# Gate projections as Strassen products ahead of the branch projections

## The diff under test

The gates of a layer are computed before all `Y` blocks and stored in DRAM (`g_keep`), from where a ring of eight buffers loads them again for the merge. The first two gate blocks are projected as before. The other 22 are taken in 11 pairs. A pair is a 2x2 block product (two output blocks by two halves of the input channels, times two halves of the tokens), done as seven products, each of 4 input blocks, three high/low terms and two matmuls of 288 columns. VectorE forms the sums of token quarters once per layer (`token_sums`); GpSimd forms four weight sums per pair and splits seven 128x512 pieces into four slots; VectorE and ScalarE combine the products in PSUM. The late rows are summed between the products, 2 or 3 per pair in layer 0 and 1 in layer 1 (`LATE_STEPS`), with their output in SBUF instead of PSUM. The `Y` blocks then run one after another, still on three banks, and the branches' `y` of the Fourier mix goes through DRAM as well. The diff is cut to its core: the schedule, TensorE's products, GpSimd's pieces and VectorE's sums.

```diff
--- before.py
+++ after.py
-PHASES = ((0, 3, 4, 4, 4, 3, 3, 3), (0, 2, 1, 1, 1, 1, 1, 1))
-SLABS = 3
+SLABS = 2
+
+
+BRANCHES = (0, 2, 1)
+GATE_AT, HALF_AT = (36, 44, 60), (0, 8, 16)
+GATES = [(br, j) for br in BRANCHES for j in range(KD)]
+PAIRS = len(GATES) // 2 - 1
+HALF = T // 2
+SUB = HALF // 2
...
+def product_order():
+
+    order = []
+    for p in range(PAIRS + 1):
+        if p < PAIRS:
+            order += [("P1", p)]
+        if p:
+            order += [("P3", p - 1), ("P4", p - 1)]
+        if p < PAIRS:
+            order += [(name, p) for name in ("P6", "P7", "P2", "P5")]
+    return order
+
+
...
+GROUP = {"P1": 0, "P2": 0, "P6": 1, "P5": 1, "P3": 1, "P7": 2, "P4": 2}
+LATE_STEPS = ([2, 3, 3, 3, 3, 3, 3, 2, 2], [1, 1, 1, 1, 1, 1, 1, 1])
 
 
...
-    for br, gate, half in ((0, 36, 0), (2, 60, 16), (1, 44, 8)):
+    for br, j in GATES[:2]:
+        order += [(("G", br, j), False, GATE_AT[br] + j)]
+    for br in BRANCHES:
         for j in range(KD):
-            order += [(("G", br, j), False, gate + j), (("Y", br, j), True, half + j)]
+            order += [(("Y", br, j), True, HALF_AT[br] + j)]
     order += [(("O", j), False, 68 + j) for j in range(KD)]
     return order
...
+            lower, upper, left, right = slice(0, 4), slice(4, KD), slice(0, HALF), slice(HALF, T)
+            moving = {"P1": (h_hi[:, lower, left], h_lo[:, lower, left]),
+                      "P2": (h_hi[:, upper, left], h_lo[:, upper, left]),
+                      "P3": (h_hi[:, upper, right], h_lo[:, upper, right]),
+                      "P5": (h_hi[:, lower, right], h_lo[:, lower, right]),
+                      "P6": (t2_hi[:, :, :], t2_lo[:, :, :]),
+                      "P7": (t3_hi[:, :, :], t3_lo[:, :, :]),
+                      "P4": (t4_hi[:, :, :], t4_lo[:, :, :])}
+
+            def strassen(l, name, p):
+
+                q = PRODUCT_AT[name, p]
+                slot = piece_slot(l, q)
+                pe.wait_ge(s_split, l * len(PRODUCT_ORDER) + q + 1)
+                if name == "P1" and p >= 2:
+                    pe.wait_ge(s_sum, sum_at(l, "C21", p - 2))
+                if name == "P6":
+                    if p:
+                        pe.wait_ge(s_snap, snap_at(l, "P2", p - 1))
+                    else:
+                        pe.wait_ge(tile_free[0], uses_of[0])
+                        pe.wait_ge(tile_free[1], uses_of[1])
+                        pe.wait_ge(t_lo, l * 4 + 1)
+                if name == "P7":
+                    if p:
+                        pe.wait_ge(s_sum, sum_at(l, "C12", p - 1))
+                    else:
+                        pe.wait_ge(tile_free[2], uses_of[2])
+                        pe.wait_ge(t_lo, l * 4 + 2)
+                if name == "P2":
+                    pe.wait_ge(s_snap, snap_at(l, "P1", p))
+                if name == "P5":
+                    pe.wait_ge(s_sum, sum_at(l, "S16", p))
+                    if p == 0:
+                        pe.wait_ge(t_lo, l * 4 + 3)
+                if name == "P3":
+                    pe.wait_ge(s_sum, sum_at(l, "S165", p))
+                if name == "P4":
+                    pe.wait_ge(s_sum, sum_at(l, "C22", p))
+                    if p == 0:
+                        pe.wait_ge(t_lo, l * 4 + 4)
+                out = group_of(name, p)
+                first = name in ("P1", "P6", "P7")
+                his, los = moving[name]
+                for k in range(4):
+                    for i, (w, r) in enumerate(((w_hi, his), (w_lo, his), (w_hi, los))):
+                        for u in range(2):
+                            mm = pe.matmul(out[:, u, :], piece(w, slot)[:, k, :], r[:, k, u * SUB:(u + 1) * SUB],
+                                           start=first and k == 0 and i == 0, stop=k == 3 and i == 2,
+                                           skip_group_check=not first)
+                mm.then_inc(s_product, 1)
 
...
+                for br, j in GATES[:2]:
+                    project(l, ("G", br, j))
+                pe.wait_ge(c_out, (l + 1) * HEADS * 3)
+                for name, p in PRODUCT_ORDER:
+                    strassen(l, name, p)
+                pe.wait_ge(s_snap, snap_at(l, "P2", PAIRS - 1))
+
                 for order, br in enumerate(BRANCHES):
                     for j in range(KD):
-                        project(l, ("G", br, j))
                         if j == 0:
                             pe.wait_ge(y_lo_s, l * 12 + 4 * (order + 1))
                             pe.wait_ge(y_hi_s, l * 12 + 4 * (order + 1))
-                        project(l, ("Y", br, j), 4, y_hi, y_lo)
-
-
+                        project(l, ("Y", br, j), 4, y_his[order], y_los[order])
+
+
...
+            def stationary(l, name, p):
+
+                q = PRODUCT_AT[name, p]
+                nth, slot = l * len(PRODUCT_ORDER) + q, piece_slot(l, q)
+                raw = pair_raw[p % 2][:, :, :].rearrange("p o (k c) -> p o k c", k=KD)
+                a11, a12, a21, a22 = (raw[:, o, k:k + 4, :] for o in range(2) for k in (0, 4))
+                before = l * PAIRS * 4 + 4 * p
+                if name == "P1":
+                    pool.wait_ge(pair_in[p % 2], 32 * (l * ((PAIRS + 1 - p % 2) // 2) + p // 2 + 1))
+                if name == "P6":
+                    pool.tensor_tensor(pair_sum[:, :, :], a21, a22, ALU.add).then_inc(s_summed, 1)
+                    pool.wait_ge(s_summed, before + 1)
+                    pool.wait_ge(s_split, l * len(PRODUCT_ORDER) + PRODUCT_AT["P1", p] + 1)
+                    pool.tensor_tensor(a21, a11, a21, ALU.subtract).then_inc(s_summed, 1)
+                    pool.wait_ge(s_summed, before + 2)
+                    pool.tensor_tensor(a11, pair_sum[:, :, :], a11, ALU.subtract).then_inc(s_summed, 1)
+                    pool.wait_ge(s_summed, before + 3)
+                if name == "P3":
+                    pool.wait_ge(s_split, l * len(PRODUCT_ORDER) + PRODUCT_AT["P2", p] + 1)
+                    pool.tensor_tensor(a12, a12, a11, ALU.subtract).then_inc(s_summed, 1)
+                    pool.wait_ge(s_summed, before + 4)
+                src = {"P1": a11, "P6": a11, "P7": a21, "P2": a12, "P5": pair_sum[:, :, :], "P3": a12, "P4": a22}[name]
+                if q >= 4:
+                    pool.wait_ge(s_product, nth - 3)
+                else:
+                    br, j = GATES[0 if piece_slot(l, q) // 2 == slot_of(l, PRE - 2) else 1]
+                    pool.wait_ge(*done(l, ("G", br, j), NT - 1))
+                pool.tensor_copy(piece(w_hi, slot), src).then_inc(s_hi_done, 1)
+                pool.wait_ge(s_hi_done, nth + 1)
+                pool.tensor_tensor(piece(w_lo, slot), src, piece(w_hi, slot).bitcast(F32),
+                                   ALU.subtract).then_inc(s_split, 1)
+
...
+            def token_sums(l):
+
+                hi = lambda k, c: h_hi[:, k:k + 4, c:c + HALF].bitcast(F32)
+                lo = lambda k, c: h_lo[:, k:k + 4, c:c + HALF].bitcast(F32)
+                dve.wait_ge(y_out, 16 * (l * 8 + 8))
+                dve.wait_ge(c_fin, (l + 1) * HEADS * 3)
+                dve.tensor_tensor(part3[:, :, :], hi(0, HALF), hi(0, 0), ALU.subtract)
+                dve.tensor_tensor(t3_f[:, :, :], lo(0, HALF), lo(0, 0), ALU.subtract)
+                dve.drain()
+                dve.tensor_tensor(t1_f[:, :, :], part3[:, :, :], t3_f[:, :, :], ALU.add)
+                dve.drain()
+                dve.tensor_tensor(t2_f[:, :, :], hi(4, HALF), t1_f[:, :, :], ALU.subtract)
+                dve.drain()
+                dve.tensor_tensor(t2_f[:, :, :], t2_f[:, :, :], lo(4, HALF), ALU.add).then_inc(t_sum, 1)
+                dve.tensor_tensor(part3[:, :, :], hi(4, HALF), hi(0, HALF), ALU.subtract)
+                dve.tensor_tensor(t3_f[:, :, :], lo(4, HALF), lo(0, HALF), ALU.subtract)
+                dve.drain()
+                dve.tensor_tensor(t3_f[:, :, :], part3[:, :, :], t3_f[:, :, :], ALU.add).then_inc(t_sum, 1)
+                dve.tensor_tensor(t4_f[:, :, :], hi(4, 0), t2_f[:, :, :], ALU.subtract)
+                dve.drain()
+                dve.tensor_tensor(t4_f[:, :, :], t4_f[:, :, :], lo(4, 0), ALU.add).then_inc(t_sum, 1)
+                low = ((t2_lo, t2_f, t2_hi), (t3_lo, t3_f, t3_hi))
+                for i, (dst, whole, top) in enumerate(low):
+                    dve.wait_ge(t_hi, l * 4 + i + 1)
+                    dve.tensor_tensor(dst[:, :, :], whole[:, :, :], top[:, :, :].bitcast(F32),
+                                      ALU.subtract).then_inc(t_lo, 1)
+                dve.wait_ge(t_hi, l * 4 + 3)
+                dve.tensor_tensor(h_lo[:, 0:4, HALF:T], t1_f[:, :, :], hi(0, HALF), ALU.subtract).then_inc(t_lo, 1)
+                dve.wait_ge(cond_sig, l + 1)
+                dve.tensor_tensor(cond_b[:, :, :], cond_b[:, :, :], cond_s[:, :, :], ALU.mult).then_inc(cond_silu, 1)
+                dve.wait_ge(t_hi, l * 4 + 4)
+                dve.tensor_tensor(t4_lo[:, :, :], t4_f[:, :, :], t4_hi[:, :, :].bitcast(F32),
```

(210 more changed lines are left out.)

131 lines of the change are left out of this document (105 added, 26 removed).

## What the kernel has to compute

```python
qa, ffa, fba, ia, za, qb, kb, vb, zb, uc, zc, gts = jnp.split(h @ w_in, split_idx, axis=-1)
...
g = jax.nn.sigmoid(gts).reshape(B, T, N_BRANCH, D_MODEL)
merged = (g[:, :, 0] * (y_a @ w_br_a) + g[:, :, 1] * (y_b @ w_br_b)
          + g[:, :, 2] * (y_c @ w_br_c))
x_new = x + gate[:, None, :] * (merged @ w_out)
```

## Baseline

| | before |
|---|---|
| median of 3 runs | 3087.1 us (3084.08 to 3087.83) |
| span of the profiled execution | 3083.2 us, granted TensorE clock 0.994 |
| PE busy | 3003.7 us (97%) |
| PEld, weight loads | 2917.0 us (95%) |
| DVE (VectorE) | 1436.7 us (47%) |
| ACT (ScalarE) | 1066.7 us (35%) |
| POOL (GpSimd) | 684.6 us (22%) |
| chain that ended last | PE 92% |
| projections' matmuls (L379) in that chain | 69% |

### Its profile

How to read it: one execution, slowest core, us unless ns; L and a number is a source line. 1 busy time by engine, 2 the same in 40 slices (tenths; PEclk the granted TensorE clock), 3 DMA queues, 4 the chain that set the end, 5 groups by cost and what they waited for, 6 DMA issues and landing times.

```text
span 3083.2 us, 43695 instructions
## 1 busy us (share of the span) xinstructions
PE 3003.7 (97%) x18272; PEld 2917.0 (95%) x18272; DVE 1436.7 (47%) x1904; ACT 1066.7 (35%) x2036; POOL 684.6 (22%) x404
## 2 busy tenths in 40 slices
PE   7999999999999999999979999999999999999999
PEld 3999999999999999999979999999999999999999
DVE  5645665666541111266247555765665420113341
ACT  5234345656542110111043344466655330101010
POOL 1211111111111223333322111111111113233332
PEclk9999999999999999999999999999999999999999
DMA  5111111111110112144211111211110201212231
GB/s 218 35 32 39 39 43 55 38 38 46 37 72 26 42 45 72 43 163 161 91 45 31 35 40 39 60 45 39 32 44 31 87 21 43 73 44 76 75 115 74
DMA packets 57747, 183.55 MB, mean 60 GB/s; under 512 B 6992, under 2 KB 14288, under 8 KB 55760
## 3 DMA queue, kind: packets, MB, share of 16 engines
q1 hardware_dynamic: 34320, 114.18, 11.9%
q10 hardware_dynamic: 23232, 66.59, 6.0%
HBM read 151.38 MB, written 20.97 MB: 56 GB/s over the span
## 4 chain that ended last, share of the span: by engine, by line
PE 92%; DVE 2%; ACT 2%; DMA 2%; ACTq 1%; issue 1%; DVEq 0%; SPq 0%
PE ps L379 69%; PE ps L578 4%; PE ps L481 4%; PE ps L555 2%; PE ps L554 2%; PE ps L565 2%; PE ps L515 1%; PE ps L618 1%; PE ps L620 1%; PE ps L538 1%; DVE b_kl L1588 1%; DMA X<-in_x_t 1%; PE ps L497 1%; PE ps L629 1%; PE ps L479 1%; PE ps L628 1%
## 5 line engine op out<-in xcount | busy, mean ns | idle before, releaser
L379 PE MATMUL ps<-h_hi,w_hi 128*128 128x384 f32 x3648 | 1237.9, 339 | 26.2 <-DVE h_lo L1406 14.0
L379 PE MATMUL ps<-h_hi,w_lo 128*128 128x384 f32 x3648 | 1221.2, 335 | 0.0
L379 PE MATMUL ps<-h_lo,w_hi 128*128 128x384 f32 x3648 | 1221.0, 335 | 0.0
L736 POOL CAST w_hi<-w_raw 128x1024 fp32r<-128x1024 f32 x200 | 202.1, 1011 | 2357.0 <-PE ps L379 2346.2
L379 PEld LDWEIGHTS ps<-h_hi,w_hi 128*128 128x128 f32 x3648 | 686.4, 188 | 32.6 <-issue 28.9
L379 PEld LDWEIGHTS ps<-h_hi,w_lo 128*128 128x128 f32 x3648 | 686.3, 188 | 1.2 <-issue 0.3
L379 PEld LDWEIGHTS ps<-h_lo,w_hi 128*128 128x128 f32 x3648 | 685.7, 188 | 0.0
L738 POOL TENSOR_TENSOR w_lo<-w_raw,w_hi 128x1024 fp32r<-128x1024 f32 x200 | 482.4, 2412 | 16.0
L1181 ACT ACTIVATE m_g<-ps 128x384 f32<-128x384 f32 x144 | 70.7, 492 | 759.5 <-PE ps L379 738.9
L1610 DVE TENSOR_REDUCE stat<-ps 128x1 f32<-128x1152 f32 (+1 forms) x144 | 178.0, 1236 | 190.1 <-PE ps L555 189.3
L1731 DVE TENSOR_TENSOR m_p<-ps,m_g 128x384 f32<-128x384 f32 x96 | 53.5, 557 | 369.2 <-PE ps L379 369.2
(11 more groups left out here) (231 smaller groups left out, 3548.4 us busy)
## 6 DMA issues: line engine op xcount, KB each, us to landing
w_raw<-in_w_full SPq DMA_DIRECT2D x152, 512.0 KB, 3.5
ada_late<-in_ada_late ACTq DMA_DIRECT2D x32, 512.0 KB, 3.6
w_raw<-in_w_half SPq DMA_DIRECT2D x48, 256.0 KB, 2.6
ada_group<-in_ada_first SPq DMA_DIRECT2D x8, 1024.0 KB, 16.4
X<-in_x_t SPq DMA_DIRECT2D x8, 576.0 KB, 17.9
y_keep<-a_y ACTq DMA_DIRECT2D x8, 576.0 KB, 2.8
y_keep<-b_z ACTq DMA_DIRECT2D x8, 576.0 KB, 2.8
X<-y_keep ACTq DMA_DIRECT2D x2, 2304.0 KB, 12.7
```

The lines of the kernel that those rows point to most:

```text
L379: mm = pe.matmul(ps[:, bank, 0:TILE], w[:, slot, k, :], r[:, k, cols_of(t)], start=(k == 0 and i == 0), stop=(k == kt - 1 and i == 2))
L736: pool.tensor_copy(w_hi[:, slot, 0:kt, :], raw).then_inc(w_hi_done, 1)
```

## Forecast, written ahead of the run

The prediction took TensorE to bound the stretch, with GpSimd deciding whether the saving is reached. Its terms, -56 + 40 + 24 + 12 us minus what GpSimd prepares ahead, gave about +15 us: 3101 us, range 3060 to 3135.

## Measured

New time over old: 1.0024, so close to no change.

The changed kernel takes 3094.2 us, the kernel before 3086.4 us (medians of 13 runs each): ratio 1.0024, 95% interval 1.0017 to 1.0031. It is slower by about 8 us.

The account below looks back on a forecast made before the run.

Parts of the forecast that it names:

- A 288-column matmul takes 133 ns, and 28 us per layer are saved.: TensorE's gate-block pairs: seven products take 22.4 us instead of 25.0, saving 2.6 us per pair, 56 us in all.
- VectorE operations with two SBUF operands hold GpSimd off, and the late sums make GpSimd the slower engine in layer 0, for 40 us.: Layer 0's pairs: late sums add 62 us to GpSimd, eating the layer's 28 us and about 12 more; layer 1 fits.
- the forecast's 241 us for nine pairs: Layer 0's nine pairs holding the late rows: GpSimd needs about 241 us where TensorE needs 202.
- The token sums delay the first P6 by about 12 us per layer.: Start of each layer's products: eleven VectorE operations, 2.7 us each, alternate with GpSimd; P6 waits; 24 us in all.
- The branches' splits cost the `Y` blocks about 3 us, four times.: `Y` blocks: without gates between, a branch's splits delay their merging, 12 us in all.
- what GpSimd prepares ahead: GpSimd's advance work: a deduction of unstated size, taken from the summed terms to reach about +15 us.
- The faster outcome that the forecast allowed for: GpSimd and VectorE collide less and token sums hide behind plain gate blocks: most of 56 us stays; faster had chance 0.32.

## Afterwards

### Why the prediction was right: slower by less than forecast

The forecast was 3101 us, slower; measured were 3094.2 us, slower by 8 us instead of 15. The main cause of the outcome: the shorter matmuls are worth 55.6 us, and the sums that the change puts on VectorE cost TensorE about 50 of them. The late sums do so by holding GpSimd off, the token sums by keeping TensorE waiting for the operand of the second product, P6, and by what follows that wait. With the late sums cut to 8 of 1,024 columns and the token sums left out, the kernel took 3044.2 us. About 13 us more go among the `Y` blocks.

- *A 288-column matmul takes 133 ns, and 28 us per layer are saved.* Right. In layer 1, 1,608 of them took 214.67 us, 133.5 ns each, so the saving is 11 x (24.95 - 22.4) = 28 us per layer. The about 13 ns beside the columns' own time (160 ns for 384 columns, 120 ns for 288) stayed the same.
- *VectorE operations with two SBUF operands hold GpSimd off, and the late sums make GpSimd the slower engine in layer 0, for 40 us.* Right in mechanism, but this term of the sum was mis-sized: about 17 us instead of 40. With the late sums cut to 8 columns the kernel took 3076.8 us. A pair took 24.4 us, not the 26.8 that the forecast's 241 us for nine pairs make. GpSimd's own operations come to 18.9 us instead of 19.9 (seven splits of 1.92 us, four sums of 1.37 us: no gap stands between a subtraction and the next cast). And a late sum costs GpSimd about 0.92 us ((24.4 - 18.9) / 6), not its whole 1.29 us, because part of the time VectorE is the one that waits: its late sums took 1.94 us on average instead of 1.29. That it is the second SBUF operand and not VectorE's time is shown by plain sums over the same columns of one operand: GpSimd's subtractions stayed at 1.29 us, and the kernel took 3077.5 us. The Trainium skill has the rule ("SBUF — State Buffer", section "SBUF: two separate sides"): a VectorE operation with two SBUF inputs and a GpSimd operation that reads SBUF take one shared port pair as an exclusive lock for the whole instruction. The trace agrees with that rule: both engines' operations stretch by a part of the other's (GpSimd's from 1.29 to 2.16 us, VectorE's late sums to 2.12 us), and beside a VectorE operation with one operand in PSUM GpSimd's cast keeps 0.61 us.
- *The token sums delay the first P6 by about 12 us per layer.* Right in mechanism, and the cost too small: without them the kernel took 3057.7 us, 36.5 us less, 18 per layer. The wait itself was forecast well: TensorE waited 10.4 us for P6's operand (`t2b`). What the forecast put at nothing is the about 8 us per layer behind that wait. In the products behind it in layer 1 the granted clock was 0.70, TensorE then waited 1.3 us for ScalarE's copy of P1, and GpSimd, held off by the sums, was late with the next pieces. How much of the 36 us until `t2b` comes from taking turns with GpSimd can only be estimated from the trace: beside an idle GpSimd such an operation took 2.6 us, eleven would be 29 us, so about 7 us do, and the rest is VectorE's own time. With GpSimd's weight sums left out the wait was 7.6 us.
- *The branches' splits cost the `Y` blocks about 3 us, four times.* The sum is right: the `Y` blocks took 156 us per layer, 6.3 us more than 864 x 173.3 ns, 12.6 us in all. No run took the splits away, so that they are the cause is read from the trace alone, not shown by a run. TensorE waits there 4.4 us per layer for VectorE's multiplications, which free the three banks, and in the chain the splits (`y_lo`, `yx_lo`) stand right before. Most of the remaining 1.9 us goes with a lower clock: it was 0.81 for the 8 us behind the longer of the two waits.
- *The sum.* The forecast's terms add up to +20; it took 5 us off for what GpSimd prepares ahead, without a working, and no run shows that term. With the measured sizes -55.6 + 17 + 36 + 13 is +10; measured are +8. The two errors in the middle (23 us too much, 12 too little) partly cancelled, so it was luck that the forecast came out nearer than its terms were. The two causes also overlap a little: taken away together they gave 50.0 us, singly 17.4 and 36.5. The faster outcome that the forecast allowed for, about 3055 us if both costs stay small, did not come; the kernel comes near it without the token sums (3057.7 us) and passes it with both taken away (3044.2 us).

Two views of the changed kernel show the point on the `Y` blocks. The first is what TensorE waits for among them in layer 0 (us in total, times, longest), the second the chain at the split for the second branch (start us, us, what):

```profile
PE ps L490 <- DVE m_p L2080: 3.0, 1, 3.0
PE ps L490 <- DVE merged L2080: 1.4, 1, 1.4
```

```profile
1337.54 1.41 DVE y_lo L1967 x2
1338.95 2.24 issue
1341.19 2.62 DVE y_lo L1967 x2
1344.42 43.94 PE ps L490 x252
```

### What to carry to other kernels

An algorithm that trades matmul columns for element-wise sums is paid on the engines that form the sums: here 55.6 us of TensorE's time were bought with work that left GpSimd at 18.9 us of a 22.4 us period, and about 8 us of VectorE's late sums per pair beside it were enough to make it the slower one (24.4 us per pair). Before work is moved beside a busy GpSimd, count VectorE's operations that read two SBUF operands there. Plain sums about as long, with one operand in SBUF, cost nothing that can be seen: 3077.5 us, beside 3076.8 us with almost no late sums. And a one-time preparation (the token sums) has to be hidden by other matmuls as long as itself: 25 us of plain gate blocks did not cover the 36 us until VectorE had the operand of P6. Its order counts too: of the eleven operations up to that operand it needs only the first five and the last, and the five between them, for other products, took 17.1 us in layer 0, more than TensorE's wait. No run tried the shorter order.

### What the runs showed of the hardware

The granted clock fell in the 10.4 us in which TensorE waited for the token sums, and stayed low behind them. The stretch before that wait in layer 1, the wait, and the one behind it (stretch, us, then busy time of PE, PEld, DVE, ACT and POOL, granted clock, DMA share, GB/s):

```profile
2562.00:2566.00 4.00, 3.69 (x27) 3.46 (x26) 3.93 (x3) 0.03 (x1) 3.92 (x2) 1.00 0.00 0
2566.00:2576.00 10.00, 0.00 (x0) 0.00 (x0) 9.93 (x4) 4.60 (x3) 9.86 (x4) 0.62 0.28 114
2576.00:2586.00 10.00, 9.28 (x48) 9.08 (x48) 10.00 (x4) 2.27 (x2) 9.84 (x4) 0.70 0.02 6
```

In the timeline of TensorE two 288-column matmuls start 0.48 us before the next two at first, 240 ns each, the pace of the 1.2 GHz level. At the end of P7 it is 0.26 us:

```profile
2577.15 0.69 PE L568 MATMUL ps<-t2b,w_hi 128*128 128x288 f32 x2
2577.63 0.69 PE L568 MATMUL ps<-t2a,w_hi 128*128 128x288 f32 x2
...
2584.38 0.42 PE L568 MATMUL ps<-t3a,w_hi 128*128 128x288 f32 x2
2584.64 0.43 PE L568 MATMUL ps<-t3a,w_lo 128*128 128x288 f32 x2
```

So the wait cost 2.7 us more than its own length: P6 and P7 took 9.1 us (2576.05 to 2585.18) instead of 6.4. In layer 0, where the granted clock was 0.80 behind the same wait, the two took 7.8 us. Among the `Y` blocks of layer 0, behind a wait of 3.0 us:

```profile
1398.00:1406.00 8.00, 8.00 (x40) 8.00 (x40) 3.18 (x5) 0.00 (x0) 0.33 (x2) 0.81 0.28 107
```
